# Four projection passes of a two-layer mixer block as 2x2 block products, seven for eight, on eight cores

**Profile.** One profiled execution on the slowest core, in us unless ns is written; L12 is line 12 of the kernel. 1 busy time (PEld: TensorE's weight loads), 2 busy tenths in 40 slices (PEclk: granted clock), 3 DMA queues, 4 the chain that ended last, 5 costly groups with the idle time before them and its releaser, 6 DMA issues.

```text
span 1736.2 us, 22007 instructions; the slowest of 8 cores (1714.7 to 1736.2 us)
## 1 busy us (share of the span) xinstructions
PE 1689.6 (97%) x8553; PEld 1419.4 (82%) x8553; DVE 900.7 (52%) x1398; ACT 540.1 (31%) x859; POOL 515.6 (30%) x453
## 2 busy tenths in 40 slices
PE   7999999999999999999999999999999999889997
PEld 2888888888788888999888888888888888778886
DVE  5765663666433333788422225565622223579972
ACT  2322222111133111333222233334311111368872
POOL 0433331111012121222244453233221111158863
PEclk9888899999999999999999999999999999989999
DMA  9756566666576666999454545666654445777641
GB/s 297 219 179 210 187 201 202 218 218 218 156 189 189 174 176 192 286 292 291 165 174 170 167 140 178 197 188 199 182 152 121 122 121 160 207 225 229 230 129 49
DMA packets 175800, 329.81 MB, mean 190 GB/s; under 512 B 13265, under 2 KB 95313, under 8 KB 175697
## 3 DMA queue, kind: packets, MB, share of 16 engines
q1 hardware_dynamic: 169938, 316.88, 60.0%
q10 hardware_dynamic: 5184, 9.44, 1.5%
q0 software_dynamic: 576, 2.10, 0.4%
HBM read 222.98 MB, written 105.38 MB: 189 GB/s over the span
## 4 chain that ended last, share of the span: by engine, by line
PE 91%; DMA 3%; ACT 2%; DVE 1%; SPq 1%; issue 1%; POOL 0%; ACTq 0%; POOLq 0%; DVEq 0%
PE ps L1564 70%; PE ps L2177 2%; PE ps L2190 2%; PE ps L2178 2%; PE ps L2149 2%; PE ps L633 1%; PE ps L1547 1%; PE ps L1911 1%; PE ps L1917 1%; PE ps L1866 1%; PE ps L1935 1%; ACT prob L2258 1%; PE ps L1937 1%; PE ps L1938 1%; PE ps L939 1%; PE ps L1537 1%
## 5 line engine op out<-in xcount | busy, mean ns | idle before, releaser
L1564 PE MATMUL ps<-whi,a_hi 128*128 128x512 f32 x1792 | 567.2, 398 | 1.6 <-DVE a_lo L1419 1.3
L1564 PE MATMUL ps<-wlo,a_hi 128*128 128x512 f32 x1792 | 559.1, 394 | 0.0
L1564 PE MATMUL ps<-whi,a_lo 128*128 128x512 f32 x1792 | 558.9, 394 | 0.0
L1564 PEld LDWEIGHTS ps<-wlo,a_hi 128*128 128x128 f32 x1792 | 341.8, 191 | 71.5
L1564 PEld LDWEIGHTS ps<-whi,a_lo 128*128 128x128 f32 x1792 | 341.7, 191 | 71.1
L1564 PEld LDWEIGHTS ps<-whi,a_hi 128*128 128x128 f32 x1792 | 336.0, 191 | 69.1 <-issue 4.5
L1308 ACT ACTIVATE a_hi<-a_raw 128x1024 fp32r<-128x1024 f32 x112 | 118.3, 1056 | 426.5 <-DVE a_raw L1412 237.8
L1191 POOL TENSOR_TENSOR wlo<-w_raw,whi 128x1024 fp32r<-128x1024 f32 x48 | 117.0, 2437 | 341.6 <-ACT whi L1198 341.6
L1419 DVE TENSOR_TENSOR a_lo<-a_raw,a_hi 128x1024 fp32r<-128x1024 f32 x112 | 159.3, 1422 | 89.8 <-ACT a_hi L1308 89.8
L1448 DVE COPY y_out<-ps 128x512 f32<-128x512 f32 (+1 forms) x54 | 46.9, 869 | 297.7 <-ACT y_out L1321 160.3
L1218 POOL TENSOR_TENSOR y_out<-t_cos,t_sin 128x1024 f32<-128x1024 f32 x38 | 94.9, 2497 | 218.4 <-DVE t_sin L1440 218.4
(11 more groups left out here) (202 smaller groups left out, 1888.3 us busy)
## 6 DMA issues: line engine op xcount, KB each, us to landing
a_raw<-hT SPq DMA_DIRECT2D x54, 512.0 KB, 6.5
x_in_s<-in_x_all SPq DMA_DIRECT2D x36, 512.0 KB, 6.3
k_st<-kT SPq DMA_DIRECT2D x16, 1152.0 KB, 12.5
hT<-a_raw SPq DMA_DIRECT2D x34, 512.0 KB, 3.2
w_raw<-in_od_w_in SPq DMA_DIRECT2D x32, 512.0 KB, 6.0
w_raw<-in_ev_w_in SPq DMA_DIRECT2D x20, 512.0 KB, 7.3
qk<-y_out SPq DMA_DIRECT2D x18, 512.0 KB, 6.4
vg<-y_out SPq DMA_DIRECT2D x18, 512.0 KB, 3.2
```

The lines of the kernel that those rows point to most:

```text
L1564: mm = e.matmul(y_ps[j][:, b, :], a[:, k, :], w[:, k, b * HB:(b + 1) * HB], start=(k == 0 and a is a_hi[j] and w is hi), stop=(k == KC - 1 ...
```

**Timings so far.**

| what | value |
|---|---|
| time, median of 3 runs | 1737.81 us (1737.02 to 1740.65) |
| span of the profiled execution, slowest core | 1736.2 us |
| spans of the 8 cores in it | 1714.7 to 1736.2 us |
| TensorE busy (matmul) | 1689.6 us, 97% |
| VectorE, ScalarE, GpSimd busy | 900.7 us (52%), 540.1 us (31%), 515.6 us (30%) |
| line 1564, the passes' matmuls, share of the chain that ended last | 70% |
| moved by DMA | 329.81 MB, mean 190 GB/s |

**Task.**

```python
# layer 0 (even_mixer); hc and xc are the context rows, treated alike
h = rmsnorm(x, norm_pre[0]) * (1.0 + scale) + shift
q, k, v, g_r, p, g_p = jnp.split(h @ w_in, cut, axis=-1)       # 1024 -> 3072
ret = from_heads(head_layernorm(o_f + o_b)) * jax.nn.silu(g_r)  # retention, both ways
pool = pool_mix(p, pool_w, pool_scale) * jax.nn.silu(g_p)
y = jnp.concatenate([ret, pool], axis=-1) @ w_out               # 1024 -> 1024
x = x + gate * rmsnorm(y, norm_post[0])
# layer 1 (odd_mixer)
q, k, v, g = jnp.split(h @ w_in, cut, axis=-1)                  # 1024 -> 4096
o = diff_attend_blocks(q, k_all, v_all, lam)
y = (from_heads(rmsnorm(o, subln) * (1.0 - lam_init)) * jax.nn.silu(g)) @ w_out
x = x + gate * rmsnorm(y, norm_post[1])
```

**Patch.**

`vg0`, `pg0`, `out0` and `v1` take their 18 row tiles as 9 pairs. The two tiles are the block rows of a 2x2 matrix whose block columns are the halves of the 1024 inputs, the weights are 2x2 blocks of 512x512, and four output blocks are made from seven block products of 12 matmuls each, as in the Winograd form of Strassen's algorithm. GpSimd makes four sums of row blocks for a pair (128x512 each, two of them on top of another), each of the seven left factors is split on ScalarE and VectorE, and the products, in three PSUM banks by turns for a pair, are added up in SBUF by one copy of a bank on ScalarE after the first and fourth products, five additions on VectorE and two on GpSimd.

The differences of weight blocks are made by GpSimd one pass or more ahead, for four pairs of chunks a pass, in place in a buffer of 1 MB that is loaded from DRAM and stored to it: `vg0`'s while `qk0` runs, `pg0`'s and `out0`'s in the first eight pairs of `vg0`, `v1`'s while `k1` runs. A pass of this kind loads 14 pieces of weights of 512 KB in place of 8. The two whole sets of split weights become seven slots of two pieces, so that a slot can be refilled once the last pair has run its product, and the weights of the pass after are loaded and split during the last pair. Half tiles are stored with 2 KB a row. The PE works on the first pair of `out0` with two turns of the retention's last tiles between its products. A number of semaphores are shared or renamed, with no other effect on what waits for what.

```diff
-    dict(name="vg0", tiles=(0, NT), src="load", layer=0, post="gate"),
-    dict(name="pg0", tiles=(0, NT), src="load", layer=0, post="gate"),
-    dict(name="out0", tiles=(0, NT), src="load", layer=0, post="residual"),
+    dict(name="vg0", tiles=(0, NT), src="load", layer=0, post="gate", seven=True),
+    dict(name="pg0", tiles=(0, NT), src="load", layer=0, post="gate", seven=True),
+    dict(name="out0", tiles=(0, NT), src="load", layer=0, post="residual", seven=True),
     dict(name="k1", tiles=(0, NT), src="norm", layer=1, post="rope", rope=1),
-    dict(name="v1", tiles=(0, NT), src="load", layer=1, post="copy"),
+    dict(name="v1", tiles=(0, NT), src="load", layer=1, post="copy", seven=True),
...
+SEVEN = [p for p, q in enumerate(PASSES) if q.get("seven")]
+PRODUCTS = [
+    dict(rows="A11", weights=("w", 0, 0)),
+    dict(rows="A12", weights=("w", 4, 0)),
+    dict(rows="S2", weights=("t", 4, 1)),
+    dict(rows="S3", weights=("t", 0, 1)),
+    dict(rows="S1", weights=("t", 0, 0)),
+    dict(rows="S4", weights=("w", 4, 1)),
+    dict(rows="A22", weights=("t", 4, 0)),
+]
+NPR = len(PRODUCTS)
+PAIRS = NT // 2
+COPIES = {0: 0, 3: 3}
+SUMS = ["U", "C11", "V", "C12", "C21"]
+SUM_AFTER = {2: ("U", "C11"), 4: ("V",), 5: ("C12",), 6: ("C21",)}
+STEP_OF = {q["rows"]: i for i, q in enumerate(PRODUCTS)}
+STEPS = [(p, m, i) for p in SEVEN for m in range(PAIRS) for i in range(NPR)]
+AT = {step: n for n, step in enumerate(STEPS)}
+AHEAD = 3
 def tiles_before(p, want=lambda q: True):
-    return sum(q["tiles"][1] for q in PASSES[:p] if want(q))
+    return sum(q["tiles"][1] for q in PASSES[:p] if want(q) and not q.get("seven"))
...
+SLOT = [[3, 4, 5, 6], [0, 1, 2, 3, 4, 5, 6], [0, 1, 2, 3, 4, 5, 6], [0, 1, 2, 3, 4, 5, 6], [0, 1, 2, 3],
+        [4, 5, 6, 0, 1, 2, 3], [4, 5, 6, 0], [1, 2, 3, 4], [3, 4, 5, 6]]
...
+    def weight_piece(p, x):
+        if p not in SEVEN:
+            return weight_chunk(p, x)
+        kind, k, b = PRODUCTS[x // 2]["weights"]
+        k += 2 * (x % 2)
+        if kind == "w":
+            chunks = w_in[p][0].rearrange("(k c) (m n) -> m c k n", c=P, n=D)[w_col[p]]
+        else:
+            chunks = w_diff[SEVEN.index(p)].rearrange("(k c) n -> c k n", c=P)
+        return chunks[:, k:k + 2, b * HB:(b + 1) * HB]
...
+            if n >= W_SLOTS:
+                e.wait_ge(*weights_done(*PIECES[n - W_SLOTS]))
+            elif n == 0:
                 for c in (KC - 2, KC - 1):
                     e.wait_ge(*weights_done(0, c))
-            e.dma_start(w_raw[:, w_slot(p, i), :], weight_chunk(p, i)).then_inc(s_w_in[w_slot(p, i)], 16)
+            if p in SEVEN and PRODUCTS[x // 2]["weights"][0] == "t":
+                e.wait_ge(s_diff_st, 16 * DIFFS * (SEVEN.index(p) + 1))
+            to = w_raw[:, w_slot(p, x), :]
+            if p in SEVEN:
+                to = to.rearrange("p (k n) -> p k n", n=HB)
+            e.dma_start(to, weight_piece(p, x)).then_inc(s_w_in[w_slot(p, x)], 16)
...
+        def pool_diff(e, p, k):
+            n = diff_number(p, k)
+            both = diff_buffer(p)
+            b11, b12, b21, b22 = (both[:, a, half(b)] for a in range(2) for b in range(2))
+            e.wait_ge(s_diff_in, CONST_IN + 16 * (n + 1))
+            e.tensor_tensor(b11, b12, b11, ALU.subtract).then_inc(s_diff, 1)
+            e.wait_ge(s_diff, SC_USED + 4 * n + 1)
+            e.tensor_tensor(b12, b22, b12, ALU.subtract).then_inc(s_diff, 1)
+            e.wait_ge(s_diff, SC_USED + 4 * n + 2)
+            e.tensor_tensor(b22, b22, b11, ALU.subtract).then_inc(s_diff, 1)
+            e.wait_ge(s_diff, SC_USED + 4 * n + 3)
+            e.tensor_tensor(b21, b21, b22, ALU.subtract).then_inc(s_diff, 1)
+        def sp_diff_store(e, p, k):
+            e.wait_ge(s_diff, SC_USED + 4 * (diff_number(p, k) + 1))
+            e.dma_start(diff_pair(p, k), diff_buffer(p)).then_inc(s_diff_st, 16)
...
+            a11, a12, a21, a22 = (rows_buffer(p, m)[:, t, k:k + 4, :] for t in range(2) for k in (0, 4))
+            out_ = s_raw[:, x]
+            if x == 0:
+                e.wait_ge(*rows_in(p, m, 1))
+                if p == BACK + 1 and m == 0:
+                    e.wait_ge(s_f_dT, NT)
+                if p - 1 not in SEVEN and p != BACK + 1 and m == 0:
+                    e.wait_ge(s_diff_st, 16 * DIFFS * (SEVEN.index(p) + 1))
+            if x == 1:
+                e.wait_ge(*rows_in(p, m, 0))
+            if n:
+                r, l = PAIR_ORDER[n - 1]
+                e.wait_ge(s_rows_lo, RAMPED + AT[r, l, STEP_OF[f"S{x + 1}"]] + 1)
+            if x in (1, 3):
+                e.wait_ge(s_S_rows, RAMPED + 4 * n + x)
+            in0, in1, op = ((a21, a22, ALU.add), (s_raw[:, 0], a11, ALU.subtract), (a11, a21, ALU.subtract),
+                            (a12, s_raw[:, 1], ALU.subtract))[x]
+            e.tensor_tensor(out_, in0, in1, op).then_inc(s_S_rows, 1)
...
+        def dve_rows(e, p, m, i):
+            e.wait_ge(s_rows_hi, RAMPED + AT[p, m, i] + 1)
+            e.tensor_tensor(split_part(a_lo, m, i), rows_block(p, m, i), split_part(a_hi, m, i), ALU.subtract)\
+                .then_inc(s_rows_lo, 1)
+        def triple(p, m):
+            banks = (0, 1, 2) if (m + (p != BACK)) % 2 == 0 else (4, 5, 3)
+            return [ps[:, b, :] for b in banks]
...
+            if i in (3, 6):
+                e.wait_ge(s_copy, copies_done(p, m, i - 3))
+            if i in (4, 5):
+                e.wait_ge(s_sum, sums_done(p, m, "C11"))
+            e.wait_ge(s_rows_lo, RAMPED + AT[p, m, i] + 1)
+            if m == 0:
+                for x in (2 * i, 2 * i + 1):
+                    e.wait_ge(*weights_done(p, x))
+            rows_hi, rows_lo = split_part(a_hi, m, i), split_part(a_lo, m, i)
+            hi, lo = block_hi(p, i), block_lo(p, i)
+            for k in range(4):
+                for x, (a, w) in enumerate(((rows_hi, hi), (rows_hi, lo), (rows_lo, hi))):
+                    mm = e.matmul(to, a[:, k, :], w[:, k, :], start=(k == 0 and x == 0),
+                                  stop=(k == 3 and x == 2))
+            mm.then_inc(s_prod, 1)
...
+        def act_copy(e, p, m, i):
+            if i not in COPIES:
+                return
+            h = COPIES[i]
+            e.wait_ge(s_prod, AT[p, m, i] + 1)
+            wait_half_free(e, p, m, h)
+            e.activation(y_half(h), triple(p, m)[i % 3], ACT.Copy).then_inc(s_copy, 1)
+        def dve_sum(e, p, m, i):
+            X, Y, Z = triple(p, m)
+            for what in SUM_AFTER.get(i, ()):
+                e.wait_ge(s_prod, AT[p, m, i] + 1)
+                if what == "U":
+                    wait_half_free(e, p, m, 2)
+                    e.wait_ge(s_copy, copies_done(p, m, 0))
+                    e.tensor_tensor(y_half(2), y_half(0), Z, ALU.add).then_inc(s_sum, 1)
+                if what == "C11":
+                    e.wait_ge(s_sum, sums_done(p, m, "U"))
+                    e.tensor_tensor(y_half(0), y_half(0), Y, ALU.add).then_inc(s_sum, 1)
+                if what == "V":
+                    wait_half_free(e, p, m, 1)
+                    e.tensor_tensor(y_half(1), y_half(2), Y, ALU.add).then_inc(s_sum, 1)
+                if what == "C12":
+                    e.wait_ge(s_sum_p, 2 * pair_number(p, m) + 2)
+                    e.tensor_tensor(y_half(1), y_half(1), Z, ALU.add).then_inc(s_sum, 1)
+                if what == "C21":
+                    e.wait_ge(s_sum_p, 2 * pair_number(p, m) + 1)
+                    e.tensor_tensor(y_half(2), y_half(2), X, ALU.add).then_inc(s_sum, 1)
+        def pool_sums(e, p, m):
+            n = pair_number(p, m)
+            e.wait_ge(s_copy, copies_done(p, m, 3))
+            e.wait_ge(s_sum, sums_done(p, m, "V"))
+            e.tensor_tensor(y_half(2), y_half(2), y_half(3), ALU.add).then_inc(s_sum_p, 1)
+            e.wait_ge(s_sum_p, 2 * n + 1)
+            e.tensor_tensor(y_half(3), y_half(1), y_half(3), ALU.add).then_inc(s_sum_p, 1)
...
+        def seven_loaded(p, m, i):
+            first = {MOD_PASS: {0: (11, 12), 1: (13,)}, BACK: {0: (13,)}, BACK + 1: {0: (9, 10), 1: (11, 12), 2: (13,)},
+                     NP_ - 4: {0: (11, 12), 1: (13,)}}
+            if m == 0 and i in first[p]:
+                return [(p, x) for x in first[p][i]]
+            n = 3 * W_SLOTS if p == BACK else min(pieces(p + 1), 13)
+            if m == PAIRS - 2 and i in (0, 2, 4):
+                return [(p + 1, i // 2)]
+            if m == PAIRS - 1 and i:
+                return [(p + 1, x) for x in (2 * i + 1, 2 * i + 2) if x < n]
+            return []
+        def seven_split(p, m, i):
+            if m == 0 and p in (MOD_PASS, NP_ - 4) and i < 2:
+                return p, (10 + 2 * i, 11 + 2 * i)
+            if m == 0 and p == BACK and i == 0:
+                return p, (12, 13)
+            if m == 0 and p == BACK + 1 and i < 4:
+                return p, (6 + 2 * i, 7 + 2 * i)
+            n = 2 * W_SLOTS if p == BACK else min(pieces(p + 1), 12)
```

(137 more changed lines are left out.)

843 lines of the change are left out of this document (576 added, 267 removed).

**After the run.** The edit cost 11.4% of the run time.

The changed kernel takes 1942.15 us (median of 4 runs, 1932.11 to 2052.56), beside 1739.23 us (median of 4) for the kernel before: a ratio of 1.1136, 95% interval 1.1058 to 1.1215. The run of 2052.56 us had one die at a granted clock of 0.78 where the others had 0.90 to 0.93, and the ratio leaves it out. The changed kernel is slower, by about 200 us. The profiled execution spans 1932.8 us on its slowest core, 1901.0 on its fastest.

The account below looks back on a forecast made before the run. The prediction took the four passes to be bound by TensorE's matmuls: 98 us fall away, less 20 in vg0, 10 before pg0, 14 at other boundaries and 5 for extra traffic, leaving 49, so 1689 us (1660 to 1722).

Parts of the forecast that it names:

- the pricing of each stage by sums: All four passes: lost time taken from VectorE's summed work and DMA bytes against bandwidth, subtracted from the 98 us saved.
- the work that falls away: Four block passes: 84 matmuls a pair in place of 96, so 432 at 0.227 us fall away, 98 us.
- gave back 49 of the 98: Whole kernel: of 98 us saved, 20 (vg0), 10 (before pg0), 14 (other boundaries) and 5 (extra traffic) are lost.
- predicted at 24 us together: Pass boundaries: 10 us of wait before pg0, 14 us at the starts of out0, k1, v1 and v1's end.
- The 10 us forecast for the last pair of vg0: End of vg0: weights, rows and stores exceed what DMA gives, some 10 us of wait before pg0.
- near 8 MB in 19 us: vg0's last pair: 10 pieces of weights, rows and stores are near 8 MB in 19 us, over what DMA gives.
- predicted at 5 us for the extra traffic: qk0 and k1: the extra traffic there costs 5 us.
- the bytes of two passes' differences: vg0: the differences of two passes add 17 MB to the 41 MB that DMA moved.
- the whole pass had 20 us: vg0: it keeps about 5 of its 24.5 us saving, so 20 us are given back.
- VectorE's work (160 of 172 us): vg0: modulation, row splits, additions and the next pass's weights keep VectorE busy about 160 of an ideal 172 us.
- the bytes (60 MB): vg0: DMA must move 60 MB, taking 190 to 215 us at 280 to 320 GB/s.
- The way to a slower time that the prediction named: Every pair: in-order queues wait on each other some 3 us, 108 us over 36 pairs, about 1750 us; slower 0.06.

**Why the prediction was wrong.**

The forecast was 1689 us, faster; measured are 1942 us. The step that failed is the pricing of each stage by sums: VectorE's work or the bytes of vg0, whichever is longer, and the bytes of a pass boundary against what DMA can move. What had been read rightly is the work that falls away: 432 matmuls of 128x512 at 0.227 us, 98 us. In v1, six of nine pairs took 19.05 us, which is 84 such matmuls with no gap. Against that, 197 us were added to the span (1736.2 to 1932.8 us), so 295 us have to be accounted for, where the prediction gave back 49 of the 98.

**The main cause** is that the products of a pair hang on chains through four in-order queues and single buffers, and that extra work put into these queues stops TensorE, though no engine and no DMA is full: the four passes took 226 us more than their matmuls. It shows in three places.

1. **Pass boundaries, the largest share, predicted at 24 us together.** The last and first pairs of the four passes took 144 us more than their matmuls; with 82 us in the inner pairs, 21 in qk0, 10 in the retention, 28 in k1 and 13 behind v1, less 4 of waits that the kernel before had too, this makes up the 295. The 10 us forecast for the last pair of vg0 were near its 13, but the pair behind it lost another 19, the end of out0 23, and the first pairs of vg0, out0 and v1 24 to 25 each. A pass's weights come in 14 pieces for 8, and most have to be loaded and split within the last pair and the first, through three raw buffers (load 4.6 to 6.9 us, rounding 1.07, remainder 1.2 to 2.4, next load; 7.0 and 10.5 us a round), and the waits of these splits stand in ScalarE's and VectorE's order ahead of the copies and additions that free the PSUM banks: at the end of vg0 VectorE waited 9.2 us for a piece of pg0, and TensorE 11.1 us for the addition behind it. TensorE's own order is one of the queues: at the end of out0 it waited 19.7 us for rows of k1's first tile, which ScalarE normalises behind k1's weight pieces, with the last pair's fifth product standing behind. With the pieces of pg0, k1, v1, q1 and g1 cut to an eighth or a sixteenth the span fell by 72 us; with their loads alone cut, by 31. The prediction priced the boundary by bytes against bandwidth ("near 8 MB in 19 us"), but DMA was busy for only 0.57 of the time at the end of pg0 and 0.26 at the end of out0. What it lacked was the latency of one round and what else waits behind it. The starts of vg0 and out0 (25 us each over their matmuls) were not cut in that run; cutting vg0's late pieces took 14 us from its first pair.

2. **Making the differences, predicted at 5 us for the extra traffic.** Without them the span fell by 67 us (56 by the median core), of it 18 before vg0 on a core at full clock there, and 23 between out0 and v1. The chain shows no full DMA but a round trip: the one buffer of 1 MB goes to DRAM and is filled again before SyncE asks for the next rows, and GpSimd waits up to 9.8 us for it with the tile's own work behind. In vg0, where the prediction had feared the bytes of two passes' differences, the inner pairs gained only 1.7 us each.

3. **vg0's inner pairs, for which the whole pass had 20 us.** They took 27.6 us for 19.05, 60 us in seven. The prediction summed VectorE's work (160 of 172 us) and the bytes (60 MB), and took the larger of two bounds. VectorE was busy 187 us in vg0 (an operation of the modulation took 1.62 us on average where 1.22 had been counted, a row split 1.05 for 0.9), DMA moved 225 GB/s at a share of 0.69, which is the 60 MB foreseen, and the pass took 269 us: neither sum is the length. Two waits hold it, and removing one leaves the other. One is VectorE's order, with four modulation operations ahead of the additions that free a bank; when the modulation's loads were cut to a sixteenth, stores landed in 4.2 us, no engine waited for them, and the pairs still took 28.1 us. The other is the half tiles' buffers, of which there is one set: their stores are asked for behind SyncE's wait for a modulation buffer and have to land before the next pair's sums. When the modulation was moved behind the additions, the pairs took 30.0 us, with 34.6 us of VectorE's waits at the first addition; with the move, small modulation loads and no differences together they took 24.9. A pair of the same pass whose additions came before the modulation's first operation took 19.0 us. So the modulation in these queues is what the two waits have in common; that taking it out of VectorE altogether would free vg0 is not shown, as no run did it, and how much of a pair is VectorE's lengthened operations beside GpSimd is open too.

The way to a slower time that the prediction named, queues that wait on each other in every pair for some 3 us and 1750 us in all, was the right mechanism at half the size: 226 us over 36 pairs are 6.3 us a pair. Slower had been given a chance of 0.06. The waits sit less evenly than named: six pairs of v1 have none, and boundaries have up to 25 us in one pair.

**The clock adds a part of each wait.** After a wait of 4 us or more the next product's matmuls follow at 0.43 us in place of 0.227, which is the 1.2 GHz level. Over the fifth products of the pairs this is 31 us, over all products of the four passes 46, contained in the sums above; the median granted clock of the dies fell from 0.98 and 0.99 to 0.92. By the section "What's actually happening" of "TensorE: Matmul & The Clock Gate" in the Trainium skill, the gate is throttled by default and activity releases it; the trace agrees, at 4.2 to 5.3 us for a fifth product after a wait, and mostly 2.7 to 3.1 for the one behind it.

**What stays open.** With the weight pieces cut small, no differences and the modulation moved behind the additions, the kernel still took 1795 us, 155 above the 1640 that the kernel before would take without the 432 matmuls. So the cuts took away 139 of the 295 us; for the rest the cause is read from the chains of the trace, and no run shows it. Seen but not taken apart are out0's first pair (45 us in every run), its inner pairs (1.6 us each over their matmuls), the retention's 10 us, and the start of v1. Those runs are single executions, good to 10 or 20 us.

**What to carry to other kernels.**

When a form with fewer matmuls replaces a plain accumulation, cost the chain from a product to its free bank and its free output buffer, link by link in each queue's order, and not only the sum of each engine. Ask at each pass boundary how many rounds of load, split and release the refill takes, and whose waits stand behind it; there an accumulation over whole weight sets had a full pass of slack and the block form has one pair. An engine at 70% with in-order waits of other data in its queue is no free engine.

**What the runs showed of the hardware.**

- VectorE's scalar_tensor_tensor of 128x1024 with two SBUF operands took 1.22 us in the kernel before, and 2.1 to 2.3 us beside GpSimd's additions of 128x512; these took 1.26 to 1.29 us at best and 2.06 to 2.26 beside it. By the section "SBUF: two separate sides" of "SBUF — State Buffer" in the Trainium skill, a VectorE operation with two SBUF inputs and a GpSimd operation that reads SBUF take one shared port pair by turns, whole instructions at a time; the trace agrees, each is lengthened by 0.8 to 1.1 us when the two streams run side by side, a little less than the other's own length.
- DMA of a half tile (256 KB) from issue to landing, medians: 2.4 us in v1, 8.2 us in vg0, 4.2 us there with the modulation's loads cut, at DMA shares of 0.36, 0.73 and 0.50. The share alone does not set it: with the modulation moved and no differences as well, it took 6.1 us at a share of 0.35.
